# Encoder layer on eight cores: where the loads of x tiles stand in SyncE's order in the output stage

### Which function is being tuned?

```python
y = (sigmoid(g_a) * (o_a @ w_branch_a) + sigmoid(g_b) * (o_b @ w_branch_b))
x = x + y @ w_out                       # the output stage
h = rms_norm(x, norm_ffn)
u = silu(h @ w_gate) * (h @ w_up)       # starts inside the output stage
x = x + u @ w_down
```

### Which lines change?

The load of tile t + 4 is taken from the head of the step two behind the last half of tile t, and put at the end of the step six behind it. In SyncE's order it then stands behind two more gate tiles and behind the store of tile t + 1. What the load waits for is as before.

```diff
     H2_AT = {STEPS.index(("X", t, 1)) + 2: t for t in range(NT)}
+    X2_AT = {STEPS.index(("X", t, 1)) + 6: t + 4 for t in range(NT - 4)}
...
         for i, (kind, a, b) in enumerate(STEPS):
-            if i in H2_AT and H2_AT[i] + 4 < NT:
-                x2_load(H2_AT[i] + 4)
             if kind == "Y":
                 if 8 * a + b + 6 < 32:
                     gate_load(8 * a + b + 6)
             elif kind == "X" and b == 1:
                 x2_store(a)
+            if i in X2_AT:
+                x2_load(X2_AT[i])
```

### Where does the old version spend its time?

The page is one execution under the profiler, slowest core; times in us unless marked ns, Lnnn a source line. Parts: engine busy times, 40 slices in busy tenths (PEclk is TensorE's granted clock), DMA queues, the critical chain, the costliest instruction groups (busy, mean ns, idle before and its releaser), DMA issues.

```text
span 970.1 us, 16483 instructions; the slowest of 8 cores (959.1 to 970.1 us)
## 1 busy us (share of the span) xinstructions
PE 936.8 (97%) x5686; PEld 447.6 (46%) x5686; DVE 392.4 (40%) x602; ACT 332.6 (34%) x540; POOL 255.3 (26%) x310
## 2 busy tenths in 40 slices
PE   4899899999999999999899999999999999999998
PEld 2465554445554445444344444444444444444443
DVE  3466448666655555786554211111111111111111
ACT  3366446477777786022232210011100111011100
POOL 5276658833322232744421500000000000000000
PEclk9799999999999999999999999999999999999999
DMA  9966545378636962786779991300022000310012
GB/s 196 230 160 128 91 102 114 77 154 181 161 83 126 211 144 82 174 207 204 211 201 223 171 152 44 123 7 1 1 87 87 1 1 1 118 56 0 1 45 86
DMA packets 62978, 107.78 MB, mean 111 GB/s; under 512 B 21937, under 2 KB 37809, under 8 KB 62514
## 3 DMA queue, kind: packets, MB, share of 16 engines
q1 hardware_dynamic: 50514, 69.89, 23.5%
q0 software_dynamic: 12384, 36.84, 23.2%
HBM read 107.84 MB, written 27.83 MB: 140 GB/s over the span
## 4 chain that ended last, share of the span: by engine, by line
PE 81%; DMA 9%; POOL 3%; DVE 3%; issue 2%; ACT 1%; SPq 0%; DVEq 0%; POOLq 0%; ACTq 0%
PE ps L572 31%; PE ps L666 16%; PE ps L462 12%; PE ps L339 9%; DMA out<-xt 5%; POOL rstd L1096 3%; DMA xt<-xe 3%; PE ps L542 3%; PE ps L414 2%; PE ps L438 2%; PE ps L479 2%; DMA gl<-gts 1%; PE ps L495 1%; PE ps L526 1%; DVE ssq L690 1%
## 5 line engine op out<-in xcount | busy, mean ns | idle before, releaser
L572 PE MATMUL ps<-hT,WGU 128*128 128x512 bf16 x1408 | 306.0, 379 | 0.0
L572 PEld LDWEIGHTS ps<-hT,WGU 128*128 128x128 bf16 x1408 | 137.6, 98 | 165.2
L1003 ACT ACTIVATE sgb<-ps 128x512 f32<-128x512 f32 x88 | 52.6, 597 | 359.6 <-PE ps L572 359.6
L806 DVE TENSOR_TENSOR uT<-ps,sgb 128x512 bf16<-128x512 f32 x88 | 60.8, 691 | 248.1 <-ACT sgb L1003 248.1
L666 PE MATMUL ps<-WD,uT 128*128 128x512 bf16 x704 | 152.6, 379 | 0.0
L462 PE MATMUL ps<-hT,wgr 128*128 128x512 bf16 x512 | 133.0, 382 | 0.4 <-DVE qq L705 0.4
L666 PEld LDWEIGHTS ps<-WD,uT 128*128 128x128 bf16 x704 | 68.9, 98 | 83.1
L1096 POOL TENSOR_TENSOR rstd<-ssq,mhalf 128x10 f32<-128x10 f32 (+2 forms) x36 | 94.4, 2623 | 40.1 <-DVE ssq L690 40.1
L1111 POOL TENSOR_SCALAR sg<-th 128x512 bf16<-128x512 f32 x64 | 41.0, 644 | 133.8 <-ACT th L952 86.2
L879 DVE TENSOR_TENSOR x2t<-ps,x2t 128x1024 f32<-128x1024 f32 x16 | 19.6, 1225 | 131.8 <-PE ps L666 131.8
L462 PEld LDWEIGHTS ps<-hT,wgr 128*128 128x128 bf16 x512 | 39.5, 97 | 51.8 <-issue 19.3
(11 more groups left out here) (104 smaller groups left out, 943.8 us busy)
## 6 DMA issues: line engine op xcount, KB each, us to landing
xt<-xe SPq DMA_DIRECT2D x29, 512.0 KB, 6.1
WGU<-w_gu POOLq DMA_DIRECT2D x22, 512.0 KB, 8.7
gts<-sg SPq DMA_DIRECT2D x64, 128.0 KB, 3.1
gl<-gts SPq DMA_DIRECT2D x32, 256.0 KB, 5.8
out<-xt SPq DMA_DIRECT2D x16, 512.0 KB, 7.7
x2t<-out SPq DMA_DIRECT2D x16, 512.0 KB, 3.7
out<-x2t SPq DMA_DIRECT2D x16, 512.0 KB, 2.7
WD<-w_dn POOLq DMA_DIRECT2D x22, 256.0 KB, 19.3
```

The lines of the kernel that those rows point to most:

```text
L572: ins = PE.matmul(bank(2 * s + half), lhsT=WGU[j][:, half, c, :], rhs=hT[:, c, u * 512:(u + 1) * 512], start=(c == 0), stop=(c == 7))
L806: DVE.tensor_tensor(out=uT[j][:], in0=bank(2 * s + 1), in1=sgb[s][:], op=ALU.mult).then_inc(s_u, 1)
L1003: ACT.activation(out=sgb[s][:], in_=bank(2 * s), func=AF.Silu).then_inc(s_silu, 1)
```

### How long did it take before?

| what | value |
|---|---|
| time, median of 3 runs | 969.51 us (966.55 to 1024.32) |
| the profiled execution, its own time | 971.16 us |
| its span on the slowest core (core 1) | 970.1 us |
| TensorE matmul busy (PE) | 936.8 us, 97% of the span |
| VectorE, ScalarE, GpSimd busy (DVE, ACT, POOL) | 392.4, 332.6, 255.3 us |
| landing of one load of x, `xt<-xe`, 29 of 512 KB, median | 6.1 us |
| landing of one store of x, `out<-xt`, 16 of 512 KB, median | 7.7 us |
| landing of one gate tile, `gl<-gts`, 32 of 256 KB, median | 5.8 us |
| DMA share of core 1 at 400 to 430 us, 430 to 460, 460 to 480 | 1.01, 0.66, 0.81 |

### What happened to the run time?

The kernel needs nearly the same time, 0.45% less.

The changed kernel took 964.78 us (median of 13 runs), the kernel before 968.92 us beside it: a ratio of 0.9955, with a 95% interval of 0.9942 to 0.9969. In two of the 13 runs after and in one before, the cores of one die had a lower clock and the run took 1020 to 1053 us; the ratio is taken from the others. The forecast was 963 us in a range of 958 to 970.

What follows compares the result with a forecast made beforehand. The prediction took TensorE, 97% busy, to bound the output stage; removing 5.3 us of waits and 1 to 2 us of lower clock, 7 us together, took 970 us to 963 us, range 958 to 970 with 8 chances in 10.

Steps and rivals of the forecast that it cites:

- The step that SyncE blocks gate tiles, and that 5.3 us of it reach TensorE: Output stage: SyncE, standing at a load of x, holds back gate tiles; VectorE waits 8.7 us, TensorE 5.3 us for h2.
- The step that a store of 14.87 us then blocks about 4 us instead of 11: SyncE's queue: with six steps, about 10 us, between store and load, a 14.87 us store blocks about 4 us, not 11.
- The step that the clock comes back, 1 to 2 us: Core 1, after its longest wait: the lower clock seen there goes away with the waits, saving 1 to 2 us.
- The sum of 7 us: Whole kernel: the 5.3 us of waits and 1 to 2 us of lower clock go, taking 970 us to 963.
- The step that a load lands well within its lead of eight steps (14.5 us), by a median of 6.1 us: Moved loads of x: each still stands about 14.5 us ahead of its residual and lands in 6.1 us in the median.
- the way to a slower kernel that the prediction named: DMA saturated from 400 to 430 us: later loads take 15 us, TensorE waits about 3 us at each first load; 976 us.
- The step that SyncE's standing is itself the loss: Output stage: SyncE stands until a store lands, 7.7 us in the median; after the change such a store blocks nothing.

### Why was the prediction right?

**The main cause.** Before, a load of x waited for a store to land, and the next store and the gate tiles stood behind it in SyncE's order. So SyncE did one store per landing: two stores of 14.87 and 14.79 us put it behind, and with 7.4 to 7.7 us for each later group against TensorE's 7.35 us it stayed behind. A gate tile was issued 14.8 us after its buffer was free and VectorE waited 6.55 us for it, TensorE 4.07 us behind VectorE. With the change that tile is issued 0.9 us after its buffer is free, and no core waits for a gate tile. The kernel went from 968.92 to 964.78 us, a ratio of 0.9955 (0.9942 to 0.9969).

**What the runs show of it.** With the gate tiles alone moved ahead of the load, SyncE still stood 63 to 73 us at stores (74 to 86 before), and the ratio was 0.9946 (0.9930 to 0.9962). With the store alone moved ahead, SyncE stood 5 to 33 us and the ratio was 0.9945 (0.9931 to 0.9959). Either half of the change is enough, and together they give no more: a gate tile costs nothing until its lateness and its landing together outrun the room between its free buffer and its use, 20.25 us for the counterpart of that tile. Before the change the two came to 27.9 us on core 1; with the gate tiles alone moved they came to 18.2 us at most over the cores, with the store alone to 24.7 us, of which at most 2.3 us reached TensorE, and with both to 17.5 us.

The other candidate, that the loads come later and leave the DMA engines to the gate tiles, falls: in time most loads came earlier (the third on core 1 at 435.03 us, before at 446.17), from 400 to 480 us a gate tile took 11.0 us to land in the median after the change and 8.0 us before, and with the loads four steps later again the kernel took 971.95 us, a ratio of 1.0021.

The Trainium skill, "DMA: Bandwidth & Descriptors", section "Anatomy of one DMA — SWDGE (gpsimd) path", says that DMA engines don't wait on semaphores: the wait happens on the issuing sequencer before dispatch. That section is about DMAs issued from GpSimd; for these, issued from SyncE, the trace agrees: the 83.9 us stand on SyncE's queue, while core 1's DMA engines were busy only 0.66 of the time from 430 to 460 us (0.98 after the change).

**The step that SyncE blocks gate tiles, and that 5.3 us of it reach TensorE.** Right. TensorE's wait for h2 fell to 1.3 us on the slowest core.

**The step that a store of 14.87 us then blocks about 4 us instead of 11.** Right in direction, too small in size: SyncE's longest stand at a store on core 1 fell from 12.7 to 7.8 us, and all of them from 83.9 to 22.9 us. The first five stores took 12.6 to 15.6 us to land after the change, where only two of them took over 7 us before. What stood behind them was still in time.

**The step that the clock comes back, 1 to 2 us.** Right. These are the stretches from 480 to 490 us on core 1, before and after (in the end PEclk, DMA share, GB/s); ahead of it TensorE had been idle for 4.07 us before the change, and not at all after it:

```profile
480.00:490.00 10.00, 10.00 (x46) 4.43 (x45) 7.88 (x11) 3.11 (x5) 4.51 (x5) 0.85 0.66 193
```

```profile
480.00:490.00 10.00, 10.00 (x54) 4.79 (x53) 7.62 (x10) 3.15 (x5) 3.25 (x4) 1.00 0.42 148
```

A mean of 0.85 lies between the two levels, 1.2 and 2.4 GHz; against 1.00 over 10 us it cost 1.5 us. The same work of TensorE, from one transposing of h2 to the next, took 9.04 us there before and 7.35 us after.

**The sum of 7 us.** A little too large. Core 1's span fell by 6.2 us (970.1 to 963.9), since 1.3 us of waits stayed. In the medians 4.1 us went: the sum was taken from a profiled execution of 971.16 us, about 2 us above the median of the kernel before. That the forecast is off by only 1.8 us is in part luck: its base of 970 us was 1.1 us above that median, its gain of 7 us 2.9 us too large, and the two partly cancel. The eight cores aren't behind alike, and the time is that of the worst one: in the profile before, TensorE waited 5.3 and 5.6 us for h2 on cores 1 and 3, and not at all on cores 0 and 2.

**The step that a load lands well within its lead of eight steps (14.5 us), by a median of 6.1 us.** Mis-sized, though it cost little. From 400 to 480 us the loads took 9.7 us in the median after the change. The 6.1 us were a median over all 29 loads of the kernel, 13 of them from its first stage; the first three that the change moved took 12.1, 14.2 and 15.2 us. On core 1 the second went at 430.46 us, with 11.2 us of its lead left, came 3.1 us too late, and 1.3 us of that reached TensorE. This is the way to a slower kernel that the prediction named, seen at one load and not at the first ones all, and not because the load was issued later (430.46 us, before 430.29). With four steps less of lead it is what decides: VectorE waits 7.2 to 10.5 us for x tiles on every core, and one load took 16.67 us.

**The step that SyncE's standing is itself the loss.** The prediction judged the change by how long a store blocks SyncE. That isn't what matters: cores 0, 2 and 4 stood 74.1, 75.7 and 80.7 us before the change without a wait of TensorE for h2. It costs only when what stands behind it is late for its reader. With the old waits put back in the changed order, SyncE stood 75 to 81 us and the kernel took 972.35 us, but by x tiles (5.0 to 14.3 us of VectorE's time) and not by gate tiles, since each load there also stood behind one more store.

Not tried: more than four buffers for x, which would ease the load's wait for a store, or stores issued from another engine's queue.

### What carries over to other kernels?

In a queue that issues in order, put a load that must wait for a store behind everything that is ready and needed sooner, and behind the next store, so that the landing of one store doesn't set the pace of the next. Here either of the two was enough. Then check the load's remaining lead against the slowest landing in that stretch and not against the median over the kernel: eight steps (14.5 us) were just about enough here, four were not. A long wait on the issuing engine is no loss by itself; look for the reader that waits for what stands behind it.

### What did the runs show of the hardware?

The stage became faster while its single DMAs became slower: from 400 to 480 us loads of 512 KB went from 5.6 to 9.7 us, and gate tiles of 256 KB from 8.0 to 11.0 us, while the DMA engines were given more at once (share 0.66 to 0.98 from 430 to 460 us). A load of 512 KB issued at 423.94 us, with the loads ten steps behind their stores, took 16.67 us; before the change one issued at 423.30 us, when SyncE had been standing, took 4.9 us. The DMA share from 423 to 440 us was 1.02 there and 0.79 before: while SyncE stood, fewer transfers were on the way, and a single one was quick.
